# Unread identity products after the logits of the first six units of each attention stage

### What does this kernel compute?

```python
def chunk_causal_attention(q, k, v, pos, scale):
    ...
        logits = jnp.einsum('bqhd,bshd->bhqs', qb, k, preferred_element_type=jnp.float32) * scale
        visible = key_chunk[:, None, None, :] <= (pb // CHUNK)[:, None, :, None]
        p = jax.nn.softmax(jnp.where(visible, logits, NEG_INF), axis=-1)
        return jnp.einsum('bhqs,bshd->bqhd', p.astype(v.dtype), v)
    ...
```

### Which lines change?

After the logits of each of the first six units of a call, TensorE makes 6, 6, 3, 3, 2 and 2 products of the identity with itself, 128x128 in float32, into columns 256 to 383 of bank 5, which nothing reads. That is 22 products in each of the three calls, 66 in all. No wait and no signal is added.

```diff
@@ -1436,9 +1436,16 @@
                                                     stop=pair.last and st == len(ts) - 1, skip_group_check=True)
                     last.then_inc(pv_done.sem, pv_done.up())
 
+                def unread(n):
+                    for _ in range(n):
+                        nc.tensor.matmul(PB[5][:, SEQ:SEQ + P], ident, ident, start=True, stop=True,
+                                         skip_group_check=True)
+
                 for i in range(len(units) + 3):
                     if i < len(units):
                         logits(i)
+                    if i < 6:
+                        unread((6, 6, 3, 3, 2, 2)[i])
                     if 2 <= i < len(units) + 2:
                         turn(i - 2)
                     if i >= 3 and units[i - 3][1] == TT - 1:
```

### What does the profiler show before the change?

One profiled execution on the slowest core, in us unless ns is written; L12 is line 12 of the kernel. 1 busy time (PEld: TensorE's weight loads), 2 busy tenths in 40 slices (PEclk: granted clock), 3 DMA queues, 4 the chain that ended last, 5 costly groups with the idle time before them and its releaser, 6 DMA issues. The chain is left out here.

```text
span 1602.2 us, 23364 instructions
## 1 busy us (share of the span) xinstructions
PE 1466.5 (92%) x8807; PEld 1256.8 (78%) x8807; DVE 1153.4 (72%) x2071; ACT 861.5 (54%) x1583; POOL 0.2 (0%) x4
## 2 busy tenths in 40 slices
PE   3999999996979999999998898899997997799888
PEld 3888879996768888788887886788886994699745
DVE  6888878968589888798798667876567435644364
ACT  1554545652456545565454666655547945575463
POOL 0000000000000000000000000000000000000000
PEclk9999999997979999999999999999998997899987
DMA  9999778530047897579875151675664441547000
GB/s 371 340 311 337 281 226 259 189 106 1 1 145 256 313 332 242 183 257 344 304 268 183 53 204 67 206 268 187 206 198 144 152 152 34 152 112 230 4 1 27
DMA packets 197380, 306.13 MB, mean 191 GB/s; under 512 B 10551, under 2 KB 158998, under 8 KB 197270
## 3 DMA queue, kind: packets, MB, share of 16 engines
q1 hardware_dynamic: 196464, 304.40, 55.8%
q10 hardware_dynamic: 806, 0.26, 0.1%
HBM read 303.59 MB, written 1.05 MB: 190 GB/s over the span
## 5 line engine op out<-in xcount | busy, mean ns | idle before, releaser
L929 PE MATMUL bank<-u_hi_lo,w_hi 128*128 128x512 f32 x1344 | 472.7, 396 | 10.4 <-DVE arena L995 10.3
L928 PE MATMUL bank<-u_hi_lo,w_lo 128*128 128x256 f32 x1176 | 327.9, 279 | 0.0
L984 DVE TENSOR_TENSOR w_lo<-weight_ring,w_hi 128x1024 fp32r<-128x1024 f32 x264 | 307.9, 1219 | 18.1 <-ACT w_hi L954 17.4
L929 PEld LDWEIGHTS bank<-u_hi_lo,w_hi 128*128 128x128 f32 x1344 | 246.1, 188 | 63.0 <-DVE arena L995 14.8
L954 ACT CAST w_hi<-weight_ring 128x1024 fp32r<-128x1024 f32 x264 | 260.4, 1048 | 38.9 <-DMA weight_ring<-in_ffn_w_gate_dram 27.0
L928 PEld LDWEIGHTS bank<-u_hi_lo,w_lo 128*128 128x128 f32 x1176 | 221.7, 189 | 7.3
L1175 DVE TENSOR_TENSOR wp_lo<-weight_ring,wp_hi 128x1024 fp32r<-128x1024 f32 (+4 forms) x149 | 167.3, 1163 | 42.6 <-ACT wp_hi L1142 42.2
L851 PE MATMUL bank<-src_hi,wp_hi 128*128 128x256 f32 (+2 forms) x672 | 191.4, 298 | 2.2 <-ACT src_hi L434 1.7
L851 PE MATMUL bank<-src_hi,wp_lo 128*128 128x256 f32 (+2 forms) x672 | 181.1, 284 | 0.0
L851 PE MATMUL bank<-src_lo,wp_hi 128*128 128x256 f32 (+2 forms) x672 | 180.7, 284 | 0.0
L353 DVE SCALAR_TENSOR_TENSOR zT<-weight_ring,silu_c,zT 128x1024 f32<-128x1024 f32 x126 | 161.6, 1282 | 4.8 <-DMA weight_ring<-in_mod_w_dram 2.1
(11 more groups left out here) (359 smaller groups left out, 2174.8 us busy)
## 6 DMA issues: line engine op xcount, KB each, us to landing
weight_ring<-in_mod_w_dram SPq DMA_DIRECT2D x72, 1024.0 KB, 6.9
weight_ring<-in_ffn_w_gate_dram SPq DMA_DIRECT2D x44, 1024.0 KB, 6.1
weight_ring<-in_ffn_w_up_dram SPq DMA_DIRECT2D x44, 1024.0 KB, 5.4
weight_ring<-in_ffn_w_down_dram SPq DMA_DIRECT2D x44, 1024.0 KB, 8.2
weight_ring<-in_hyb_w_in_dram SPq DMA_DIRECT2D x16, 1024.0 KB, 8.2
weight_ring<-in_w_in_e_dram SPq DMA_DIRECT2D x16, 1024.0 KB, 5.9
weight_ring<-in_w_in_o_dram SPq DMA_DIRECT2D x13, 1024.0 KB, 5.3
weight_ring<-in_hyb_w_out_dram SPq DMA_DIRECT2D x4, 1024.0 KB, 4.8
```

The costliest lines, as they stand in the source:

```text
L928: nc.tensor.matmul(bank[:, 0:SEQ], w[1], u[:, 0:SEQ], start=False, stop=False, skip_group_check=True)
L929: last = nc.tensor.matmul(bank[:, :], w[0], u, start=kt == 0, stop=kt == KT - 1, skip_group_check=True)
L984: nc.vector.tensor_tensor(part_view(wl, n, part), raw, part_view(wh, n, part).bitcast(F32), ALU.subtract).then_inc(w_lo.sem, w_lo.up())
```

### What were the times without the change?

| | before |
|---|---|
| time, median of 3 runs | 1607.81 us (1603.09 to 1609.54) |
| the profiled execution, its own time | 1604.01 us |
| its span | 1602.2 us |
| mean granted TensorE clock | 0.955 |
| PE / PEld / DVE / ACT busy | 92% / 78% / 72% / 54% |
| first call of attention (16 units) | from 946.7 us |
| second call (16 units) | from 1320.1 us |
| third call (32 units) | from 1508.6 us |

### Did it help?

New time over old: 1.0036, so close to no change.

The change made the kernel slower: 1612.51 us against 1606.76 us before (medians of 20 runs each). The ratio is 1.0036, 95% interval 1.0024 to 1.0048, so 3.8 to 7.7 us more, 5.8 us in the middle. One of the 20 executions of the changed kernel took 2133.42 us at a mean granted clock of 0.643, and the ratio leaves it out.

The account below looks back on a forecast made before the run. It took TensorE, waiting for softmax rows in the first units and later nearly filled, to set the stages; products not fitting waits lie on the path. Terms +2, -1 and 0 us sum to about +1 us: 1607.5 us, between 1601 and 1613.5.

Parts of the forecast that it names:

- the stated range: Whole kernel: between 1601 and 1613.5 us around a forecast of 1607.5 us.
- the premise: All three attention stages: all 22 added products stand ahead of the first transposes and output products in TensorE's order.
- First call: forecast +2 us: First attention stage: 4.8 us of products, about 2.5 fits waits, no clock to win, so +2 us.
- the price of a product: Each added product of 128 columns: two instructions, 0.22 us in all at full clock.
- what fits the waits: First attention stage: about 2.5 of 4.8 us of products fits TensorE's waits.
- The busy share that the prediction quotes: First attention stage: TensorE busy 3.12 of 4 us with the granted clock at 1.00.
- Second call: forecast -1 us: Second attention stage: clock back some 10 us earlier saves 3.3 us, products at low clock cost about 2.5, so -1 us.
- the gain of about 3.3 us: Second attention stage: two pairs of heads back at full clock, 1.65 us saved each, 3.3 us.
- Third call: forecast 0: Third attention stage: up to 1.4 us of clock gain against about as much of unfitted products, so 0.
- a clock gain of up to 1.4 us: Third attention stage: up to 1.4 us won from the short half-clock stretch.
- The way to a slower kernel: Two stages: clock stays at half through the products, 7 us beyond their waits, 1619 us; slower by over 0.5% given 0.09.

### Why was the prediction wrong?

**The outcome and its cause.** The kernel got slower by 5.8 us (ratio 1.0036, 1.0024 to 1.0048), and its three calls of attention are 6.10 us longer in the two traces. The cause is that each call got 22 unread products, 20 of them ahead of its first output product (the product that ends a pair of heads), while TensorE waited too little there to take them in. Up to that point its recorded waits were 0.8 us in the first call and 1.8 us in the third, and 20 products take 4.5 us there (0.223 us each) and 5.1 us (0.257 us each). Waits of TensorE from the first logits (L1406) to the first output product (L1434), in the first call before, in the first call after, in the third before, and in the third after:

```profile
PE bank L1406 <- DVEq L1203: 1.0, 1, 1.0
PE bank L1419 <- DVE arena L1533: 0.8, 2, 0.6
```

```profile
PE bank L1406 <- DVEq L1203: 1.0, 1, 1.0
```

```profile
PE bank L1406 <- ACTq L1164: 2.0, 1, 2.0
PE bank L1419 <- DVE arena L1533: 1.0, 1, 1.0
PE bank L1434 <- ACT arena L1484: 0.6, 1, 0.6
PE bank L1406 <- DVE arena L1509: 0.3, 1, 0.3
```

```profile
PE bank L1406 <- ACTq L1164: 2.0, 1, 2.0
PE bank L1434 <- ACT arena L1491: 0.4, 1, 0.4
```

(The columns are the total in us, how many, the longest. The first line of each is the wait ahead of the call, where no product can go.) After the change nothing of these waits is left in the first call and 0.4 us in the third, and the first output product comes later by 2.7 us (10.30 us after the start of the call for 7.58) and by 2.1 us (9.29 for 7.18). In the first call the clock is at 1.00 before and after, so 4.5 - 2.7 = 1.8 us of the products fitted: 0.8 us in recorded waits, and 1.0 us must have gone into shorter gaps that the view doesn't list, since what TensorE did there besides the recorded waits and the unread products took 6.8 us before and 5.8 us after. With six of the 22 put at another place of the same stretch the first call took 42.32 us and its first output product came at 10.30 us, both as in the changed kernel: with TensorE never waiting, the sum of its work counts. With the first twelve products alone the first call took 41.13 us, with the last ten alone 40.12 us, without any 39.25 us, with all 42.31 us: the excess is 1.9, 0.9 and 3.1 us.

**The forecast as a whole.** It set +2, -1 and 0 us for the three calls, together +1 us, and gave a time 0.3 us under the kernel before. The measured terms are +3.06, +0.55 and +2.49 us. All three were forecast too low, each because the products cost more than was set for them. The measured time lies in the stated range, and within 0.5% of before as was held most likely, but the direction and the terms were missed. Part of the premise was misread from the order of the code: not all products stand ahead of the first transposes, but 15 of the 22, and 20 ahead of the first output product.

**First call: forecast +2 us, measured +3.06.** The direction and the reason were right and the price of a product was too (0.22 us forecast, 0.223 measured), though by luck in the working: 1.03 us for four instructions of 256 columns is 0.26 us each and not 0.22; it is from start to start that four of them take 0.86 us where nothing waits. The mis-sized term is what fits the waits: 2.5 us was assumed, and of 4.9 us for 22 products only 1.8 fitted. The busy share that the prediction quotes (3.12 of 4 us) looks like more room than there is, since 0.66 of those 0.88 idle us lay ahead of the first logits, where no product is issued. The clock was at 1.00 before and after, as said.

**Second call: forecast -1 us, measured +0.55.** Here the prediction was right that packed work brings the clock back early, and right in the gain of about 3.3 us. With twelve products and the same start as before, the stretch behind the first 4 us is at 1.00, where before it was at 0.50 for more than 12 us; in the changed kernel two pairs take 4.24 and 3.74 us instead of 5.40 and 5.41, 2.8 us gained, or 3.3 without the products among them. What was mis-sized is the cost: 2.5 us forecast, 3.8 measured (the first output product comes 3.3 us later, and the two products behind it add 0.5 us). Twelve products were enough to bring the clock back: with them and the same start the call took 35.77 us, with all 22 38.04 us.

**Third call: forecast 0, measured +2.49.** This is the step that failed most. The prediction set a clock gain of up to 1.4 us against "about as much" of unfitted products, without a sum. The rows give 5.1 us of products up to the first output product against 1.8 us of recorded waits, of which 0.4 stayed, and at most 1.4 us of clock, so about 2.3 us are left; 2.1 was measured, and the last two products added 0.5 more (the first two output products are 4.24 us apart, and the following ones 3.75 as before). A product costs 0.257 us there, not 0.22: the price was carried over from the first call. So 2.6 us of delay were there at the second output product, and if the clock gave back up to 1.4 us, the unfitted products were 2.6 to 4.0 us. That the whole call also ends near this value is partly chance. The delay was 2.6 us at the sixth output product, 1.6 at the tenth and 2.5 at the last, because the later stretches at half clock lie at other places; and with all products in the first and third call and none in the second, the third call took 72.30 us with the same code.

**The way to a slower kernel** that was named, the clock staying at half through the products of two calls, didn't happen: it stood near half for the first 3.6 us of the second call and at 1.00 through the products of the other two. The kernel got slower with the products mostly at full clock. Its 1619 us also doesn't come out of its terms: 7 us on top of 1607.8 is 1614.8, and 7 us in each of two calls 1621.8.

**What the prediction left out** is that the length of a call also depends on what ran before it. Without any product inside, the second call took 37.54 and 37.59 us when the first call took 39.3 us, and 34.85 us when products made the first call 1.9 or 3.1 us longer. The Trainium skill says in "TensorE: Matmul & The Clock Gate", section "What's actually happening", that the clock gate's timing is free-running and doesn't reset when a kernel starts, so that the point at which the clock changes varies with where the first product falls in it. The second call fits this, by 2.7 us in a call whose code was the same. The third call shows that its start isn't the whole of it: without products it took 65.42 and 65.57 us in the kernel before, and 68.79 us when only the second call had products, with starts 561.95, 561.93 and 562.00 us behind the start of the first call. Why its clock then stays at half longer is open. In the change as made the share of the second call is hidden: the first call got 3.1 us longer, and the second came out at 38.09 us with that shift and at 38.04 without it. Against the 34.85 us that it takes behind a longer first call with no products inside, its products cost 3.2 us.

It also sets a limit to what was shown. The excess of the first call, and that of the other two up to their second output product, is shown by traces. For the kernel as a whole the parts don't add up: with the products in the second call alone it was slower by 0.22% (0.09 to 0.35%), with those in the first and third alone by 0.32% (0.18 to 0.45%), and with all by 0.36%. That twelve products in each call made the whole kernel faster by 0.29% (0.11 to 0.46%) and ten by 0.33% (0.19 to 0.46%) is measured, but only partly explained: with twelve, the first call was 1.9 us longer, the second 3.3 us shorter and the third 1.1 us longer, and the stretches between and behind the calls were 2.5 us shorter; for ten, the one trace is of an execution 7.5 us over that kernel's median and doesn't show where the time went. How the third call's later stretches at half clock come about stays open.

### What carries over to other kernels?

Filler for a clock gate has to be counted against the waits that lie behind the place where it is issued, up to the next result that others wait for, and not against a busy share: here 4.5 to 5.1 us of filler met 0.8 to 1.8 us of recorded waits. Stop when the clock is back: with twelve products it was back within 4 us in the call that needed it, and the ten behind them added 2.3 us at a clock that was already full. Where clock stretches of some microseconds set a stage's length, compare kernels by several traces and by the unchanged kernel too: making the first call 1.9 us longer went with -2.7 and +3.5 us in the two calls behind it, whose code was untouched.

### What did the runs show of the hardware?

- In the second call without products TensorE was busy 11.38 of 12.00 us with short waits, and the clock stayed at 0.50 throughout. From the same start with twelve products TensorE was busy 4.00 of 4.00 us, and the clock was at 1.00 in the stretch behind.
- Before the second and third call TensorE waits 2.01 us for ScalarE, which spends 1.28 us of it on a table load, and before the first it waits 0.99 us. In the second call the clock fell right behind that wait in both traces of the kernel before, and stayed at 1.00 with twelve products in each call. With the twelve in the first call alone it fell about 1 us after the start of the second. So the same wait does or doesn't cost the clock, by what lies around it.
- A product of the identity in float32 on 128 columns held the next instruction back by 0.223 us in the first call and 0.257 us in the third, both at a granted clock of 1.00. The runs don't show why; the logits beside it have 96 rows in the first and 64 in the third.
